# Down matrices of the experts issued from ScalarE's DMA queue in a two-layer encoder trunk

### What does this kernel compute?

```python
def reference(x, ...):
    for l in range(DEPTH):                      # DEPTH = 2
        ...                                     # projection, attention, pooling
        x = x + jnp.concatenate([o_diff, o_mla, o_pool], axis=-1) @ w_out[l]
        x = x + _hier_moe(_rms_norm(x, norm2_g[l]), ...)
    return x

def _hier_moe(h, wg, bg, we, be, w_gate, w_up, w_down):
    # 1024 tokens of 1024 values, 4 groups of 8 experts; each token goes to the
    # best 2 experts of its best group
    ...
    def expert_block(args):
        xb, e = args
        return (jax.nn.silu(xb @ w_gate[e]) * (xb @ w_up[e])) @ w_down[e]   # 1024x256, 1024x256, 256x1024
    ys = lax.map(expert_block, (xs, block_eid)).reshape(cap, d)
    y = jnp.zeros((t + 1, d), jnp.float32).at[slot_tok].add(ys * slot_w[:, None])
```

### Which lines change?

In the expert phase the loads of down matrices leave SyncE's program and stand in ScalarE's, behind its copy of its half of the down product (`keep_y`), which itself waits for `down_full`. The matrices of the five experts loaded first (0, 2, 7, 1, 3) are still issued by SyncE, before the phase or at its start. SyncE counts the down products on but waits for them no more, except ahead of the next layer's loads. `load_down` is as it was; slots and experts are the same.

```diff
-            def phase3():
+            def phase3(layer):
...
-                def body(first, last):
+                def load_freed(e, p, last):
+                    steady(act)
+                    for x, q in (((2, 2), (7, 3)), ((4, 0),), ((5, 1),), ((6, 2), (11, 4)), ((8, 0),), ((9, 1),))[p]:
+                        if not (last and x > 7):
+                            load_down(act, layer, e + x, q, dn_loaded[q])
+
+                def body(j, first, last):
                     for p in range(6):
                         r = p % 2
                         act.wait_ge(s.gu_full, guf.next())
                         act.activation(sg, GU[:, 0:FF], ACT.Silu).then_inc(s.silu_ready, 1)
                         if not (first and p == 0):
                             keep_y(1 - r)
+                            load_freed(j * (2 * GRP), p, last)
                         if not (last and p >= 4):
                             keep_rows(r)
...
@@ SyncE @@
-                def dn_next(e, q):
-                    load_down(sp, layer, e, q, dn_loaded[q])
-
                 def group(e, g, first, no_fourth):
                     used(s.gu_full, guf.next())
                     gu_next(e + 4, 0)
                     if not first:
-                        used(s.down_full, dn.next())
-                        dn_next(e + 2, 2)
-                        dn_next(e + 7, 3 + g)
+                        dn.next()
                     used(s.gu_full, guf.next())
                     gu_next(e + 5, 1)
-                    used(s.down_full, dn.next())
-                    dn_next(e + 4, 0)
+                    dn.next()
                     used(s.gu_full, guf.next())
                     gu_next(e + 6, 2)
                     if not no_fourth:
                         gu_next(e + 11, 4 - g)
-                    used(s.down_full, dn.next())
-                    dn_next(e + 5, 1)
+                    dn.next()
...
                 used(s.down_full, dn.next())
-                dn_next(NE - 2, 2)
                 dn_used = dn.last(), dn.next(), dn.next()
```

More of the change, by code:

```diff
@@ L1243, in body @@
                             keep_y(1 - r)
+                            load_freed(j * (2 * GRP), p, last)
                         if not (last and p >= 4):
                             keep_rows(r)
[L1246 to L1249, removed]
+                body(0, True, False)
+                with n.loop(act, "p3", 1, NPASS // 6 - 1) as j:
+                    body(j, False, False)
+                body(NPASS // 6 - 1, False, True)
                 keep_y(1)
@@ L1269, in _ @@
                 barrier(act, phase)
-                phase3()
+                phase3(layer)
                 overflow_scalar(act, layer, layer + 1)
```

### What does the profiler show before the change?

One profiled execution on the slowest core, in us unless ns is written; L12 is line 12 of the kernel. 1 busy time (PEld: TensorE's weight loads), 2 busy tenths in 40 slices (PEclk: granted clock), 3 DMA queues, 4 the chain that ended last, 5 costly groups with the idle time before them and its releaser, 6 DMA issues.

```text
span 2200.8 us, 35090 instructions
## 1 busy us (share of the span) xinstructions
PE 2001.4 (91%) x12392; PEld 1063.3 (48%) x12392; DVE 1102.1 (50%) x2291; ACT 543.5 (25%) x1010; POOL 226.2 (10%) x311
## 2 busy tenths in 40 slices
PE   5999988999999779999699999799999996999992
PEld 3555545666666533333155555456666663333330
DVE  3545556666666442323135554666666664323224
ACT  0212123343444211111111111334444441111110
POOL 0000001111111111111000000011111111112110
PEclk9999999999999989999899999899999997999996
DMA  6011031311121479999721210332111116999986
GB/s 246 39 38 56 21 134 49 116 58 57 65 68 48 178 293 403 383 405 393 290 98 73 91 62 19 125 125 76 58 57 57 57 56 261 361 396 396 390 342 265
DMA packets 90488, 368.97 MB, mean 168 GB/s; under 512 B 14208, under 2 KB 15488, under 8 KB 71936
## 3 DMA queue, kind: packets, MB, share of 16 engines
q1 hardware_dynamic: 71936, 312.47, 37.2%
q0 software_dynamic: 13824, 33.58, 3.9%
q10 hardware_dynamic: 4608, 21.37, 2.4%
HBM read 321.23 MB, written 62.91 MB: 175 GB/s over the span
## 4 chain that ended last, share of the span: by engine, by line
PE 70%; issue 11%; DMA 8%; DVE 8%; ACT 1%; POOL 1%; SPq 0%; DVEq 0%; POOLq 0%; ACTq 0%
PE PS L712 17%; PE PS L1006 11%; PE PS L904 9%; DMA work<-h_dram,work 6%; PE PS L1022 6%; PE PS L832 5%; PE PS L854 3%; PE PS L722 3%; PE PS L835 3%; PE PS L867 2%; PE PB L845 2%; PE PA L845 1%; DVE work L1512 1%; DMA qreg<-y_dram 1%; PE PA L995 1%
## 5 line engine op out<-in xcount | busy, mean ns | idle before, releaser
L1006 PE MATMUL PS<-wreg,work 128*32 128x512 f32 x1920 | 284.5, 596 | 0.0
L1307 DVE COPY work<-PB 128x512 f32<-128x512 f32 (+1 forms) x232 | 157.2, 678 | 245.5 <-PE PB L769 103.1
L712 PE MATMUL PS<-wreg 128*128 128x512 f32 (+2 forms) x640 | 237.9, 525 | 1.8 <-ACT wreg L1098 1.8
L904 PE MATMUL PS<-wreg,work 128*128 128x512 f32 x512 | 227.5, 598 | 0.7
L1006 PE MATMUL PS<-qreg,work 128*32 128x512 f32 x1152 | 227.7, 597 | 0.0
L1512 DVE CUSTOM_DVE_ANT_0 work<-PS,wreg 128x1024 f32<-128x1024 f32 x128 | 152.5, 1220 | 94.5 <-PE PS L832 94.3
L1167 ACT ACTIVATE work<-work,mn 128x1024 f32<-128x1024 f32 x128 | 146.8, 1148 | 183.7 <-DVE mn L1512 181.8
L712 PE MATMUL PS<-wreg,work 128*128 128x512 f32 (+2 forms) x480 | 178.3, 524 | 0.0
L712 PEld LDWEIGHTS PS<-wreg 128*128 128x128 f32 x640 | 118.6, 190 | 102.7 <-issue 88.0
L1006 PEld LDWEIGHTS PS<-wreg,work 128*32 128x32 f32 x1920 | 75.4, 110 | 174.1 <-issue 169.4
L1735 DVE TENSOR_TENSOR work<-work,PS 128x256 f32<-128x256 f32 x48 | 20.2, 421 | 269.9 <-ACT work L1241 269.9
(11 more groups left out here) (213 smaller groups left out, 2777.9 us busy)
## 6 DMA issues: line engine op xcount, KB each, us to landing
wreg<-in_w_gate SPq DMA_DIRECT2D x40, 1024.0 KB, 7.8
wreg<-in_w_up SPq DMA_DIRECT2D x40, 1024.0 KB, 11.4
wreg<-in_w_down SPq DMA_DIRECT2D x40, 1024.0 KB, 12.8
qreg<-in_w_gate SPq DMA_DIRECT2D x24, 1024.0 KB, 6.5
qreg<-in_w_up SPq DMA_DIRECT2D x24, 1024.0 KB, 9.0
qreg<-in_w_down SPq DMA_DIRECT2D x24, 1024.0 KB, 13.3
out<-work SPq DMA_DIRECT2D x32, 512.0 KB, 2.7
wreg<-in_alibi SPq DMA_DIRECT2D x16, 1024.0 KB, 5.5
```

The source lines that it names most:

```text
L712: t = pe.matmul(PS[:, c * HALF:c * HALF + w], hT1[odd][:, k, :], win[:, k, c0:c0 + w], start=(k == 0), stop=(k == KD - 1))
L904: t = pe.matmul(OUT[half], catT[:, k, :], wo[:, k, half * HALF:(half + 1) * HALF], start=(k == 0), stop=(k == 5))
L1006: m = pe.matmul(GU[rows, :].rearrange("p (m n) -> p m n", m=2), gT[r][:, k, rows], gate_up_of(home(expert_in(t, b), g))[:, :, k, :], start ...
L1307: t = dve.tensor_copy(dst, src)
```

### How fast was the old version?

| what | value |
|---|---|
| time, median of 3 runs | 2204.28 us (2200.91 to 2205.54) |
| profiled execution, its own time | 2202.58 us |
| its span in the profile | 2200.8 us |
| TensorE (PE) busy | 2001.4 us, 91% |
| ScalarE (ACT) busy | 543.5 us, 25% |
| queue q1 (SyncE's), both layers | 312.47 MB, 37.2% of 16 engines |
| queue q0 (GpSimd's, gathers and scatters) | 33.58 MB, 3.9% |
| queue q10 | 21.37 MB, 2.4% |
| down matrices into `wreg`, issue to landing | 12.8 us median, 40 loads |
| down matrices into `qreg`, issue to landing | 13.3 us median, 24 loads |

### What was predicted before the run?

The prediction took TensorE and the DMA engines as both full in the expert stage, with the gather on the path's edge. 0.65 us for about 42 loaded passes, some 28 us, gave 2204 + 28 = 2232 us, range 2192 to 2285.

### Did it help?

The edit cost 2.4% of the run time.

| | before | after |
|---|---|---|
| time, median of 4 runs each | 2204.87 us (2200.91 to 2205.54) | 2256.08 us (2254.21 to 2261.93) |
| ratio, 95% interval | 1 | 1.0241 (1.0218 to 1.0263) |
| profiled execution, its own time / span | 2202.58 / 2200.8 us | 2254.21 / 2252.4 us |
| TensorE busy | 2001.4 us | 2018.6 us |
| gather waits of TensorE in the two expert stages | 10.7 + 10.4 = 21.1 us | 27.7 + 29.3 = 57.0 us |

The kernel is 51 us slower. The same bytes moved. In the page's table of queues after (packets, MB, share of 16 engines), 57 MB stand on ScalarE's queue q10 instead of SyncE's q1; the other 21 MB of q10 were there before.

A forecast was written before the change was run, and what follows sets the result against it.

The forecast's parts named there:

- the gather stands on the edge, and the matrices have room: Expert stage: TensorE never waits for an expert's matrix, but for the token-row gather, 4.1 us in four of twelve gathers.
- ScalarE's time for issuing costs nothing: ScalarE, behind its down-product copy: about 0.4 us per issue costs nothing, as its next operand is microseconds away.
- the queues share the DMA engines in turn: Expert-stage gathers: with both weight queues holding work, the gather's share falls from a half to a third.
- The stretch: Gathers beside two weight queues: the 5.2 us that traffic costs a gather grow by up to 2.6 us.
- the size: Expert stages of two layers: 0.65 us net for each of about 42 loaded passes, some 28 us slower.
- The relief by longer passes: Expert stage: longer passes relieve the DMA engines, one reason to take only 0.65 us net per pass; no separate size.
- The way to the other side: Expert stage: smaller single-queue backlog, gathers sooner, about 8 us of waits gone per layer, about 2188 us; faster by over 0.2%: 0.2.

### Why the prediction came out as it did

The main cause of the 51 us: in one pass of three, SyncE puts 4 MB of gate and up matrices into its queue just before GpSimd's scatter and gather. The change put a 1 MB down matrix into a queue of its own at that same moment. The gather of these passes (the burst gather), which TensorE already waited for, landed in 13.2 us on average where it had taken 10.4, since three queues now took turns where there had been two. Moving only this one load of the three-pass cycle, 7 of the 27 a layer, made the kernel as slow as the whole change (2257.4 us). Issuing it one step later on the same queue took the whole loss away (2204.14 us against 2205.56).

Point by point:

- **That the gather stands on the edge, and the matrices have room** was right. All the added waiting is at the transposes that read gathered rows: 57.0 us in the two expert stages, 21.1 before.
- **That ScalarE's time for issuing costs nothing** was right. With all the down loads still issued by ScalarE, and only the one beside these 4 MB issued later, the kernel was as fast as before (2204.14 us).
- **That the queues share the DMA engines in turn, so that the gather's share falls from a half to a third while both weight queues hold work**, was right, counted in packets of the profile (the pieces in which it records a transfer). In the kernel before, from 900 to 904 us, SyncE's queue moved 213 packets and GpSimd's 214; in the changed kernel, from 907 to 911 us, SyncE's moved 123, ScalarE's 123 and GpSimd's 122. The Trainium skill says the same in "DMA: Bandwidth & Descriptors", section "Queues, rings and completion order": each DMA engine goes round the queues that hold work, a packet at a time; by that rule, the trace agrees. In the DMA engines' time the gather's queue never had a half, as its packets are smaller than the matrices': it fell from 25.9% to 17.4% in these stretches. The stretch, put at up to 2.6 us of each gather, came to 2.8 us on average for the burst gathers, and to 3.0 us (13.26 instead of 10.26) for the one that was looked at.
- **The step that failed is the size: 0.65 us for each of about 42 passes, 28 us in all, where 51 us were measured.** The loss isn't spread over the passes. It sits in 12 burst gathers (six a layer), and in each the stretch is paid whole, as there was no slack to absorb it: 35.9 us more waiting, 3.0 us for each. The other gathers made TensorE wait no longer than before; the one two passes behind the burst gather even lands 1.9 us sooner.
- **A term was missing: TensorE's clock.** The sum priced the waits at their length alone. TensorE's busy time grew by 17.2 us with the same 12392 matmuls, and all of it in the two expert stages (599.3 us there instead of 580.7). At the end of 11 of the 12 waits for burst gathers (3.0 to 6.1 us each), or just behind it, the granted clock falls to 1.2 GHz for a while, 51 us in all; before, where these waits were at most 2.1 us, it fell once, behind the longest. The windows around such a wait (length, busy us by engine, then clock, DMA share, GB/s) in the kernel after, where TensorE waited 3.90 us up to 916.25:

```profile
902.00:912.00 10.00, 10.00 (x101) 3.02 (x94) 2.16 (x5) 0.53 (x2) 1.58 (x2) 1.00 1.00 395
912.00:924.00 12.00, 8.10 (x50) 3.17 (x50) 3.40 (x9) 1.03 (x2) 2.03 (x2) 0.72 1.00 405
924.00:936.00 12.00, 12.00 (x118) 4.24 (x114) 3.87 (x10) 1.55 (x3) 2.23 (x2) 1.00 0.69 260
```

and around the 0.90 us wait at 905.99 in the kernel before:

```profile
895.00:907.00 12.00, 11.10 (x110) 4.00 (x102) 3.41 (x10) 1.23 (x3) 2.14 (x3) 1.00 1.02 407
907.00:919.00 12.00, 12.00 (x120) 4.38 (x118) 3.54 (x9) 1.66 (x4) 1.22 (x2) 1.00 1.01 398
```

A clock of 0.72 is a mixture of the levels 1.2 and 2.4 GHz. In the matmuls of the gate and up product after that wait (least, median and longest ns) the longest took 1063 ns, where 617 ns was the longest in this expert stage of the kernel before:

```profile
L1006 PE MATMUL PS<-qreg,work x32: 592/593/1063, 918.2 to 926.7; 128*32 128x512 f32 x32
```

The 35.9 us of waits and the 17.2 us of slower matmuls make 53.1 us, against the 51.6 us between the two profiled executions. That the clock falls because of the waits is read from the traces; no run took it away by itself. With all down loads on ScalarE's queue but the harmful one later, the longest wait after the first gather of a stage was 1.6 us, the clock didn't fall behind any of them, and TensorE's busy time in the two stages was 581.4 us, against 580.7 before.
- **The relief by longer passes**, which the forecast used to lower the loss, is there, but where it helps nobody: the DMA engines are free for a tenth of the time in the two stretches read (from 850 to 950 us their share is 0.90 and 0.89, and was 0.99), and the gathers with spare time land sooner, while the burst gather meets a full engine all the same.
- **The way to the other side**, gathers landing sooner as the single queue's backlog shrinks, and about 2188 us, didn't come. Even with the harmful load put off, the gather waits fell only to 13.3 us, and new waits of 6.3 us for the down matrices themselves took most of that back.

### What carries over to other kernels?

Here the DMA engines were full, and a second weight queue added no rate; it took turns away from the transfer that had been alone beside the first. Before moving loads to another queue, look for the small transfer that TensorE waits for with no slack, and see what each queue holds when it is issued; what counts is the moment, not the number of bytes moved. If the loads must move, issue them when that transfer is under way or has landed, and look whether the late load has then reached the edge itself. A wait also costs more than its length where the granted clock falls behind it, here 1.4 us on top of each 3.0.

### What did the runs show of the hardware?

- While several queues held work, each moved the same number of packets, though their sizes differed: 213 and 214 in 4 us of the kernel before, 123, 123 and 122 in 4 us of the changed one. What a turn costs the others goes with the packet's size. Worked out from the shares of 16 engines in these 4 us, ScalarE's packets (4.1 KB on average) held an engine for 0.17 us each, SyncE's (7.2 KB) for 0.27 us. No run moved the same load in both sizes.
- Counts over a whole flight mislead about the sharing. GpSimd's queue moved 288 packets in the flight of every burst gather read here, since these are the scatter and the gather themselves, and ScalarE's 272 in one of them are a whole down matrix. Where ScalarE's queue held the two down matrices of another pass, it moved 517 packets in a gather's flight beside the same 288, and SyncE's 222.
- The total stayed at 397 to 410 GB/s beside a burst gather, with one weight queue as with two. The Trainium skill has it in "DMA: Bandwidth & Descriptors", section "Issuing engines are not separate DMA queues", that transfers begun on several engines run on the same 16 DMA engines and interleave, and that the gain is in issue time alone; the trace agrees.
